# Two-layer GDN and MLA encoder: side work around the attention value and query jobs put in another order

## The edit

Only the order of the steps changes; every step stays as it is. `kr` moves from between the `kn` jobs to behind `vt` 0, and stands there with `qk` 0 and 1. The four `q2` steps move back, to before `vt` 0 and behind `vt` 1. `t_o` 0 stands before `qk` 2 and 3. `t_o` 1 moves from before `vt` 3 to behind `uq` 4. Each `osq` moves behind the `uq` jobs: `osq` 0 to 3 stand behind the second to fifth `uq` job, and `onrm` 0 to 3 behind the third to sixth. Before, `onrm` 0 stood behind the second `uq` job, and `osq` n + 2 behind `onrm` n; now `osq` n + 1 stands behind `onrm` n.

```diff
--- before.py
+++ after.py
@@ -186,7 +186,6 @@
     behind[3].append(("trig", 0))
     for n, at_ in enumerate((7, 9, 10, 13)):
         behind[at_].insert(0, ("vtrans", n))
-    behind[14] += [("q2", 0), ("q2", 1), ("kr", 0)]
     for n, at_ in enumerate((1, 3)):
         behind[at_].insert(0, ("ktrans", n))
     steps = [[(step, lv)] for lv in range(len(SIZES)) for step in ("lvP", "lvV")]
@@ -208,23 +207,24 @@
             o.extend(ready[at_unit])
             at_unit += 1
         o.extend(behind[n])
-    o += [("q2", 2), ("q2", 3), ("lnexp", 1), ("qk", 0), ("qk", 1), ("qd", 0)]
+    o.append(("q2", 0))
     job("vt", 0)
+    o += [("qk", 0), ("qk", 1), ("qd", 0), ("kr", 0)]
+    job("vt", 1)
+    o += [("q2", 1), ("q2", 2), ("q2", 3), ("lnexp", 1), ("t_o", 0)]
+    job("vt", 2)
     o += [("qk", 2), ("qk", 3), ("qd", 1)]
-    job("vt", 1)
-    o.append(("t_o", 0))
-    job("vt", 2)
-    o += [("t_o", 1), ("osq", 0)]
     job("vt", 3)
-    o.append(("osq", 1))
     for n, i in enumerate((4, 5, 0, 1, 2, 3)):
         job("uq", i)
         if i >= 4:
             late.append(("qrope", i - 4))
-        if 1 <= n <= 4:
-            o.append(("onrm", n - 1))
-        if 1 <= n <= 2:
-            o.append(("osq", n + 1))
+        if n == 0:
+            o.append(("t_o", 1))
+        if n >= 2:
+            o.append(("onrm", n - 2))
+        if 1 <= n < 5:
+            o.append(("osq", n - 1))
     o += [("exptanh", 0), ("sc", 0), ("osplit", 0), ("osplit", 1)]
     for n in range(6):
         job("gate", 1 + n)
```

## The program it belongs to

```python
# branch A, per head and chunk, after the triangular solve
qk = jnp.einsum('bhncd,bhnmd->bhncm', q, k) * decay
q_decay = q * jnp.exp(gc)[..., None]
o = jnp.einsum('bhck,bhkv->bhcv', qd_i, state) + jnp.einsum('bhcm,bhmv->bhcv', qk_i, v_new)
...
o_a = _rms_norm(o_a, gdn_norm_w[l]) * jax.nn.silu(z_a.reshape(b, s, GDN_HEADS, GDN_DV))
# branch B
q_b = (_rms_norm(cq, q_a_norm_w[l]) @ w_uq[l]).reshape(b, s, MLA_HEADS, MLA_QK_DIM)
kv_b = (_rms_norm(ckv, kv_a_norm_w[l]) @ w_ukv[l]).reshape(b, s, MLA_HEADS, MLA_NOPE + MLA_V)
k_pe = jnp.broadcast_to(_rope(k_rope, cos, sin)[:, :, None, :], (b, s, MLA_HEADS, MLA_ROPE))
```

## Where the time went without the edit

| what | before |
|---|---|
| median of 3 runs | 1032.44 us (1031.33 to 1034.24) |
| the profiled execution's own time | 1032.44 us |
| its span | 1030.6 us |
| TensorE busy | 1011.0 us (98%) |
| VectorE busy | 730.4 us (71%) |
| ScalarE busy | 558.7 us (54%) |
| GpSimd busy | 99.7 us (10%) |
| mean granted TensorE clock | 0.995 |

### Profiler output for the unedited kernel

One profiled execution on the slowest core, in us unless ns is written; L12 is line 12 of the kernel. 1 busy time (PEld: TensorE's weight loads), 2 busy tenths in 40 slices (PEclk: granted clock), 3 DMA queues, 4 the chain that ended last, 5 costly groups with the idle time before them and its releaser, 6 DMA issues.

```text
span 1030.6 us, 24322 instructions
## 1 busy us (share of the span) xinstructions
PE 1011.0 (98%) x10626; PEld 984.6 (96%) x10626; DVE 730.4 (71%) x1024; ACT 558.7 (54%) x791; POOL 99.7 (10%) x76
## 2 busy tenths in 40 slices
PE   9999999999999999999999999999999999999996
PEld 8998999899999999999999989998999999999995
DVE  7887767687576788654599668658866777885553
ACT  7665675745444554434466655757463455454431
POOL 0010000400001322100000100005000013220000
PEclk9999999999999999999999999999999999999998
DMA  8544433334565466666535344434356636666561
GB/s 297 165 125 144 143 107 124 102 123 164 174 193 165 147 204 190 200 198 191 182 103 185 108 141 147 124 102 124 120 167 183 192 121 201 199 192 200 187 184 41
DMA packets 45609, 163.86 MB, mean 159 GB/s; under 512 B 5184, under 2 KB 5440, under 8 KB 45504
## 3 DMA queue, kind: packets, MB, share of 16 engines
q1 hardware_dynamic: 45360, 162.16, 50.4%
q10 hardware_dynamic: 144, 0.15, 0.1%
HBM read 161.25 MB, written 1.05 MB: 157 GB/s over the span
## 4 chain that ended last, share of the span: by engine, by line
PE 88%; DVE 7%; ACT 2%; issue 2%; DMA 0%; SPq 0%; DVEq 0%; ACTq 0%
PE dense L613 23%; PE dense L614 22%; PE dense L615 22%; DVE wlo L1450 2%; PE sides L1070 1%; PE sides L1045 1%; PE sides L1044 1%; PE sides L918 1%; PE dense L597 1%; PE sides L597 1%; PE dense L596 1%; PE dense L598 1%; PE sides L598 1%; PE sides L596 1%; PE sides L910 1%
## 5 line engine op out<-in xcount | busy, mean ns | idle before, releaser
L1450 DVE TENSOR_TENSOR wlo<-raw,whi 128x1024 fp32r<-128x1024 f32 (+1 forms) x303 | 392.0, 1302 | 195.7 <-ACT whi L1105 195.2
L1105 ACT ACTIVATE whi<-raw 128x1024 fp32r<-128x1024 f32 (+2 forms) x305 | 315.8, 1044 | 213.2 <-PE dense L615 192.5
L613 PE MATMUL dense<-uh,whi 128*128 128x256 f32 x768 | 221.7, 289 | 3.7 <-issue 2.5
L614 PE MATMUL dense<-ul,whi 128*128 128x256 f32 x768 | 214.3, 279 | 0.2 <-issue 0.2
L615 PE MATMUL dense<-uh,wlo 128*128 128x256 f32 x768 | 214.2, 279 | 0.0
L613 PEld LDWEIGHTS dense<-uh,whi 128*128 128x128 f32 x768 | 145.8, 190 | 6.1 <-issue 2.7
L614 PEld LDWEIGHTS dense<-ul,whi 128*128 128x128 f32 x768 | 145.2, 189 | 1.1 <-issue 0.8
L615 PEld LDWEIGHTS dense<-uh,wlo 128*128 128x128 f32 x768 | 145.1, 189 | 0.3 <-issue 0.3
L613 PE MATMUL dense<-fuh,whi 128*128 128x256 f32 x512 | 142.5, 278 | 0.4 <-DVE ful L1822 0.4
L614 PE MATMUL dense<-ful,whi 128*128 128x256 f32 x512 | 141.5, 276 | 0.0
L615 PE MATMUL dense<-fuh,wlo 128*128 128x256 f32 x512 | 141.5, 276 | 0.0
(11 more groups left out here) (320 smaller groups left out, 2087.1 us busy)
## 6 DMA issues: line engine op xcount, KB each, us to landing
raw<-weights SPq DMA_DIRECT2D x304, 512.0 KB, 4.0
xT<-x_t SPq DMA_DIRECT2D x4, 256.0 KB, 5.5
out_t<-xT SPq DMA_DIRECT2D x4, 256.0 KB, 2.3
cst<-consts SPq DMA_DIRECT2D x1, 512.0 KB, 8.1
prm_all<-params ACTq DMA_DIRECT2D x1, 150.0 KB, 4.0
pos_i<-pos SPq DMA_DIRECT2D x1, 128.0 KB, 7.7
cst<-consts SPq DMA_DIRECT2D x1, 6.0 KB, 7.7
```

The lines of the kernel that those rows point to most:

```text
L613: mm(o_, h_[:, ws], ahi[:, k0 + k, :], start=is_first, stop=False, skip_group_check=True)
L614: mm(o_, h_[:, ws], alo[:, k0 + k, :], start=False, stop=False, skip_group_check=True)
L1105: return A(o_, i_, ACT.Copy)
L1450: TT(wlo[s][:, 0:w], raw[s][:, 0:w], f32(whi[s][:, 0:w]), ALU.subtract).then_inc(lo_ready, 1)
```

## Measured

Run time went up by 0.99%.

| what | before | after |
|---|---|---|
| median | 1033.34 us (1031.33 to 1034.98, 4 runs) | 1043.49 us (1041.62 to 1045.19, 4 runs) |
| ratio, 95% interval | | 1.0099 (1.0073 to 1.0126) |
| span of the profiled execution | 1030.6 us | 1042.4 us |
| TensorE busy | 1011.0 us | 1013.2 us |
| waits of TensorE for GpSimd | none | 8.5 us in 6 waits |

A forecast was written before the change was run, and what follows sets the result against it. The prediction took TensorE as the bound, with nothing to win. Waits of 1.24 us before three `onrm` matmuls sum to 3.7 us a layer, 7.4 us for two, giving 1040 us, between 1036 and 1044.5; chance of slower 0.88.

The forecast's parts named there:

- TensorE is the limit and nothing can be won: From 172.1 to 206.0 us TensorE is busy without gaps; reordering the same instructions cannot shorten its row of matmuls.
- The late rotary key costs nothing: First half: ScalarE's copy of `vt` 0 waits for `kr`, but TensorE needs that bank three jobs later; no loss.
- Which matmuls wait: Second half: TensorE waits 1.2 us before `onrm` 1, 2 and 3 of each layer, not before `onrm` 0.
- The size of a wait: Between `onrm` matmuls: 3.3 us of chain against 2.06 us of TensorE work; 3 x 1.24 = 3.7 us a layer.
- The strongest way to the other side: Squares and additions follow tighter, leaving a few tenths of wait each; time stays at 1033.5 us, chance of same 0.09.

## Review

### Why the prediction was right, and which terms of its sum were too small

**The cause.** The order change made the kernel 10.15 us slower (1033.34 to 1043.49 us), because TensorE now waits six times for a loop over three engines, 8.5 us in its view of waits and 9.9 us from matmul to matmul. The sum of squares of a pair of heads (`onrm`, a matmul with ones) needs a square from ScalarE and an addition from GpSimd. The changed order puts this square behind the logarithm and exponential of the matmul before it, and that matmul is only one `uq` job (a job of the query projection, 2.06 us) back. Two runs isolate this. The changed kernel with only ScalarE's squares put two steps ahead again took 1034.91 us (ratio to before 1.0013, interval 0.9995 to 1.0030). The kernel before with only squares 1 to 3 put one step later on ScalarE took 1040.96 us (1.0063, interval 1.0039 to 1.0087).

**TensorE is the limit and nothing can be won: right.** It said that TensorE is busy without gaps from 172.1 to 206.0 us before, so that a new order can only add waits. The changed kernel has the same 24322 instructions, and the new entry among TensorE's waits that costs time is 8.5 us for GpSimd's addition.

A late square stops everything behind it, though the `uq` matmuls behind an `onrm` matmul need nothing from it: the first of them starts at 205.07 us, behind the `onrm` matmul of 204.51 us that had waited 1.29 us. The Trainium skill ("TensorE: Matmul & The Clock Gate", "The mechanism") says that matmuls start and end strictly in program order. The trace agrees.

**The late rotary key costs nothing: right.** It said that `kr` (the rotary key) behind the values' projection job `vt` 0 holds up ScalarE's copy of that job, but that TensorE needs this PSUM bank only three jobs later. ScalarE did stand still for 4.41 us at this copy, as its timeline in the kernel after shows, and TensorE took 23.88 us for this half in layer 0 against 23.79 us before:

```profile
178.54 1.08 ACT L1105 ACTIVATE vt<-dense 128x512 f32<-128x512 f32 x2 [4.41 <-DVE krz L1629]
```

**Which matmuls wait: right.** It named `onrm` 1, 2 and 3 of each layer, six waits, and none at `onrm` 0. The trace has six, none at `onrm` 0. That nothing behind gives the loss back was right as well: 9.9 us are lost at these matmuls, and the medians differ by 10.15 us.

**The size of a wait: too small.** The prediction counted 3.3 us from the end of an `onrm` matmul to the end of GpSimd's addition, against 2.06 us of work: 1.24 us a round, 3.7 us a layer and 7.4 us in all. The three rounds lost 1.84, 1.50 and 1.50 us a layer, and with 0.11 us behind the last 9.9 us in all. Three terms were too small:

- The matmul, by 0.2 to 0.3 us in each round. It was counted at 0.86 us, its share of a stream in which one matmul starts before the one ahead of it ends. But the logarithm waits for its end. TensorE's timeline in the kernel before has its start 1.06 us ahead of the logarithm's (192.47 us), so 0.2 us could be read before:

```profile
191.41 1.02 PE L1020 MATMUL sides<-sq,cst 128*128 128x512 f32 x2
```

  After a wait it is 1.16 us (204.51 to 205.67 us), as the matmul itself takes 1.13 us and not 1.02 us. The weight load now starts together with the matmul; in a stream it starts 0.43 us ahead (194.84 and 195.27 us). That this makes the 0.1 us is likely, but not shown. TensorE's timelines in the kernel after (first the loads, then the matmuls):

```profile
204.50 0.30 PEld L1020 LDWEIGHTS sides<-sq,cst 128*128 128x128 f32 x2 [1.49 <-POOL sq L1914]
```

```profile
204.51 1.13 PE L1020 MATMUL sides<-sq,cst 128*128 128x512 f32 x2 [1.29 <-POOL sq L1914]
205.07 0.68 PE L613 MATMUL dense<-lath,whi 128*128 128x256 f32 x1
```

- The restart: the matmul starts 0.05 to 0.06 us after the addition's end (204.45 to 204.51 us), which was counted at nothing.
- The addition of the first round, 1.69 us and not 1.32 us. It began at 198.29 us, while VectorE was in an operation with two SBUF inputs. That is 0.37 us more in one round of each layer.

A round was counted at 3.3 + 0.86 = 4.16 us. The second and third took 3.26 + 0.06 + 1.16 = 4.48 us (logarithm to the addition's end, restart, matmul to logarithm), and the first 1.06 + 3.65 + 0.05 = 4.76 us. That is 13.72 us for the three and not 12.48 us. Without waits they take 8.88 us and not 3 x 2.92 = 8.76 us. So 1.24 - 0.12 = 1.12 us a layer come on top of 3.72 us: 4.84 us.

**The strongest way to the other side** was that squares and additions would follow each other tighter, so that only a few tenths of a wait remain. It did not come: in the second round of the changed kernel the way from the logarithm's start to the addition's end takes 204.45 - 201.19 = 3.26 us, nearly the 3.27 us of the kernel before (192.47 to 195.74 us). The addition counts in full: with GpSimd's addition cut from 1.31 to 0.77 us, by leaving out half of its columns, a round fell from 4.48 to 3.94 us, and the kernel took 1040.13 us.

### What to carry to other kernels

Where one list orders the work of all engines, read for each small step how long its loop is, from the end of a matmul over the other engines to the next matmul that needs it, and how much work of the limiting engine lies between; idle engines don't help if the loop is longer. Order within one engine matters as much as between jobs: with the square ahead of the logarithm in the same step, ratio to before 1.0018 (interval 1.0000 to 1.0035), behind it 1.0099. Count a matmul in such a loop from its start to the start of what waits for it, here 1.06 to 1.16 us, and not by its share of the stream, 0.86 us (this share fits only where TensorE's own work is summed).

### What the runs showed of the hardware

In these timelines GpSimd's addition and VectorE's operations with two SBUF inputs run one after the other, not side by side. VectorE's timeline in the kernel after, beside the additions of 192.83 to 194.12 us and 198.29 to 199.98 us:

```profile
193.10 1.57 DVE L1636 TENSOR_TENSOR qr<-qr,cosT 128x512 f32<-128x512 f32 x1
...
196.78 0.68 DVE L1636 TENSOR_TENSOR qr<-qr,cosT 128x512 f32<-128x512 f32 x1
...
198.10 0.75 DVE L1718 SCALAR_TENSOR_TENSOR oT<-oT,prm_all,rn 128x512 f32<-128x512 f32 x1
199.18 1.87 DVE L1450 TENSOR_TENSOR wlo<-raw,whi 128x1024 fp32r<-128x1024 f32 x1 [0.33 <-ACT whi L1105]
```

The multiplication of these lines takes 1.57 us inside the first addition and 0.68 us outside; it ends 0.55 us after the addition. The second addition starts inside VectorE's operation of 198.10 us and takes 1.69 us, where the first, at 192.83 us, takes 1.29 us. That one began inside a VectorE operation too (192.49 us, 0.69 us), but this one reads one of its inputs from PSUM, and the addition was not lengthened. The weight split of 199.18 us starts inside the second addition and takes 1.87 us, where it took 1.23 us alone (at 160.67 us of the kernel before). With the square put ahead of the logarithm, an addition began at 198.96 us behind such a split and took 1.93 us.

The Trainium skill ("SBUF — State Buffer", "SBUF: two separate sides") describes the port pair shared by the two engines as an exclusive lock, taken for the whole instruction by whichever starts first, for VectorE operations with two SBUF inputs too. The traces agree: each lengthened instruction ends 0.1 to 0.2 us less than its own length after the end of the one that held it up.

One run tests one direction. In the changed kernel with GpSimd's addition on half of the columns, the addition took 0.74 us. The same multiplication, again begun 0.27 us after it, took 1.01 us and not 1.57 us, and again ended 0.54 us after the addition. GpSimd's and VectorE's timelines of that run:

```profile
192.51 0.74 POOL L1914 TENSOR_TENSOR sq<-sq,q 128x256 f32<-128x256 f32 x1 [27.50 <-ACT sq L1276]
```

```profile
192.78 1.01 DVE L1636 TENSOR_TENSOR qr<-qr,cosT 128x512 f32<-128x512 f32 x1
```

No run here took VectorE's work away from beside an addition, so that the addition is held up by VectorE stays a reading of the timelines.
